# A hybrid encoder layer on 8 cores: per-head K, V and Q generation regrouped into two-phase slots

## The chip, the cores and the metric

The kernel runs on the eight cores of one Trainium2 chip. Each core works on its own quarter of one of the two sequences; no core waits for another. The metric is the device time of the slowest core, in microseconds.

## The reference

One encoder layer: a hybrid mixer (a bidirectional gated linear recurrence beside multi-head latent attention), a cross-attention to a short memory, and a convolutional feed-forward part. The change lies in the latent attention, which is cut to what matters here:

```python
q = (c_q @ w_uq).reshape(B_, S_, MLA_HEADS, QK_HEAD)          # 8 heads, 64 + 32 dims
kv = (c_kv @ w_ukv).reshape(B_, S_, MLA_HEADS, QK_NOPE + V_DIM)
k_nope, v = kv[..., :QK_NOPE], kv[..., QK_NOPE:]
k = jnp.concatenate([k_nope, k_rope_h], axis=-1)              # one rope key for all heads
q = rms_norm(q, q_norm)
k = rms_norm(k, k_norm)
# rotary on the last 32 dims of q and k, then softmax(q k^T * scale) v over all 8192 keys
```

## The kernel before, in words

A small scheduler (`Sched.op`) takes each operation in program order, appends it to the list of its engine (PE, ACT, DVE, POOL, SP), and works out which semaphore counts it has to wait for from the buffers that it reads and writes. Every engine runs its list in order. So the order in which the Python code calls `op` is the order on each engine, and nothing overtakes.

The stages follow each other with barriers: memory keys and values, the mixer's input projection with the recurrence, latent attention, output projection, cross-attention, feed-forward. In the attention a core has 2050 queries of its own (2048 and two halo rows), in five blocks of 410, and all 8192 keys, in 64 tiles of 128.

`do_head` (L1099) runs one head. For each of its five query blocks it loops over 64 key tiles plus a lookahead of two. In step t it issues the QK matmul of tile t (L1112) into one of PSUM banks 0 to 2, then the exponential of tile t-2 on ACT (L1120, with the key's norm as its scale) and the PV matmul of tile t-2 (L1122) into an accumulator bank (6 or 7). At the end of a block comes the reciprocal of the softmax sums (L1139); the block's remaining steps (L1144 to L1149) are put off to step 4 of the next block. While head h runs, the inputs of head h+1 are generated in the background: from step 10 on, in every seventh step, after the PV matmul, one unit of a list `bg` is taken and issued. That is eight units per block, 40 per head. K, V and Q tiles, and the key norms, are double buffered by head. `gen_units(h)` (L1096) gives the list: 16 K units, one final K unit, 16 V units and five Q units, 38 in all; the order of the list alone sets which block gets which kind. Blocks 1 and 2 of a head thus hold eight K units each, block 3 the final unit and seven V units, block 4 eight V units, block 5 one V unit and five Q units. The last head has none.

A K unit (`unit` in `kgen_units`, L994) handles 512 keys: one PE matmul (L997) into bank 3 or 4, its square on ACT (L1002), its copy with a gain on DVE (L1004), and then eight PE matmuls with one column each (L1012, L1014) that sum the squares over the partitions into bank 5 (`SSK`). The final unit turns these sums into norms (L1020 to L1023). A V unit (L1034) has four PE matmuls of 64 columns (L1041) and one DVE copy (L1045). A Q unit (L1053) has two PE matmuls for the query block (L1060), two for its rotated form (L1067), a square on ACT (L1074), and, through the helper `fm_rstd` (L426), one PE matmul that sums the squares (L432), a logarithm (L437) and an exponential (L440) on ACT; then five DVE operations (L1077 to L1091) apply norm, gain and rotation. It takes three banks of the pool 3, 4, 5.

For head 0 there is no attention to run beside, and `gen_units(0)` is issued on its own ahead of the first head (L1159), with banks 0 to 4.

Of the kernel before, what the change touches and what calls it, by code (L numbers as in the profile page):

```python
# [219 lines left out]
def _build(CH, dbg, stop, holder):  # L220
# [37 lines left out]
    with ExitStack() as st:  # L258
# [9 lines left out]
        def PS():  # L268
            pool = ps_pool[0]
            b = psum[pool[psi[0] % len(pool)]]  # L270
            psi[0] += 1
            return b
# [28 lines left out]
        def op(eng, fn, reads=(), writes=(), dma=None):  # L301
            return S.op(eng, fn, [b.r for b in reads], [b.r for b in writes], dma)
# [24 lines left out]
        def ppc(name, i=0, rows=slice(0, 128)):  # L327
            o, n = PPL[name]
            return PP.ap[rows, o + i:o + i + 1]
# [93 lines left out]
            else:  # L423
                op("dve", lambda e: e.tensor_copy(out=dst, in_=src), reads=[pb], writes=[dstT])

        def fm_rstd(sq_list, rows_out, n, dim, SCR):  # L426
            pb = PS()

            def mm(e):
                ins = None  # L430
                for i, (b, ap, rk, base) in enumerate(sq_list):
                    ins = e.matmul(pb.ap[0:rows_out, 0:n], lhsT=ONESB.ap[base:base + rk, 0:rows_out], rhs=ap,  # L432
                                   start=(i == 0), stop=(i == len(sq_list) - 1))
                return ins
            op("pe", mm, reads=[b for b, _, _, _ in sq_list] + [ONESB], writes=[pb])
            rb = SCR()
            op("act", lambda e: e.activation(out=rb.ap[0:rows_out, 0:n], in_=pb.ap[0:rows_out, 0:n], func=AF.Ln,  # L437
                                             scale=1.0 / dim, bias=c_eps[0:rows_out]),
               reads=[pb, CONST], writes=[rb])
            op("act", lambda e: e.activation(out=rb.ap[0:rows_out, 0:n], in_=rb.ap[0:rows_out, 0:n], func=AF.Exp,  # L440
                                             scale=-0.5), reads=[rb], writes=[rb])
            return rb
# [524 lines left out]
        def SCRB():  # L967
            b = scrB[sbi[0] % len(scrB)]
            sbi[0] += 1
            return b  # L970
# [15 lines left out]
        for kt_ in KT:  # L986
            op("dve", lambda e, kt_=kt_: e.tensor_copy(out=kt_.ap[64:96, :], in_=ETS.ap[64:96, :]), reads=[ETS], writes=[kt_])

        def kgen_units(h):
            kt = KT[h % 2]  # L990
            rk = RK[h % 2]
            units = []

            def unit(kb):  # L994
                c0 = kb * 512
                pk = PS()
                op("pe", lambda e: e.matmul(pk.ap[0:64, :], lhsT=WUKV.ap[:, h * 128:h * 128 + 64],  # L997
# [6 lines left out]
                op("dve", lambda e: e.tensor_scalar(out=kt.ap[0:64, c0:c0 + 512], in0=pk.ap[0:64, :],  # L1004
                                                    scalar1=ppc("gk", 0, slice(0, 64)), scalar2=None, op0=ALU.mult),
                   reads=[pk, PP, sq], writes=[kt])

                def mms(e):
                    ins = None
# [6 lines left out]
                    return ins  # L1016
                op("pe", mms, reads=[sq, ETS, ONESB], writes=[SSK])

            def final():
                op("dve", lambda e: e.tensor_scalar(out=rk.ap[:, 0:NKT], in0=SSK.ap[:, 0:NKT], scalar1=1.0, scalar2=96.0 * EPS,  # L1020
                                                    op0=ALU.mult, op1=ALU.add), reads=[SSK], writes=[rk])
                op("act", lambda e: e.activation(out=rk.ap[:, 0:NKT], in_=rk.ap[:, 0:NKT], func=AF.Ln), reads=[rk], writes=[rk])
                op("act", lambda e: e.activation(out=rk.ap[:, 0:NKT], in_=rk.ap[:, 0:NKT], func=AF.Exp, scale=-0.5),  # L1023
                   reads=[rk], writes=[rk])
            for kb in range(NKB):
                units.append((lambda kb=kb: unit(kb), [3, 4]))
            units.append((final, [3, 4]))
            return units

        def vgen_units(h):  # L1030
            vv = VV[h % len(VV)]
            vv3 = VV3[h % len(VV)]

            def unit(kb):  # L1034
                c0 = kb * 512
                pv = PS()

                def mmv(e):
# [6 lines left out]
                op("dve", lambda e: e.tensor_copy(out=vv3[:, kb * 4:(kb + 1) * 4, 0:64],  # L1045
                                                  in_=pv.ap[:, 0:256].rearrange("p (t c) -> p t c", c=64)),
                   reads=[pv], writes=[vv])
            return [(lambda kb=kb: unit(kb), [3, 4]) for kb in range(NKB)]

        def qgen_units(h):  # L1050
            qt = QT[h % 2]

            def unit(q0, n):  # L1053
                pq = PS()
                pr = PS()

# [7 lines left out]
                def mmr(e):  # L1064
# [8 lines left out]
                sq_ap = sq.ap.bitcast(BF16)  # L1073
                op("act", lambda e: e.activation(out=sq_ap[0:96, 0:n], in_=pq.ap[0:96, 0:n], func=AF.Square),  # L1074
                   reads=[pq], writes=[sq])
                rb = fm_rstd([(sq, sq_ap[0:96, 0:n], 96, 0)], 96, n, 96.0, SCRB)
                op("dve", lambda e: e.scalar_tensor_tensor(  # L1077
                    out=qt.ap[0:64, q0:q0 + n], in0=pq.ap[0:64, 0:n], scalar=ppc("gq", 0, slice(0, 64)), in1=rb.ap[0:64, 0:n],
                    op0=ALU.mult, op1=ALU.mult), reads=[pq, rb, PP], writes=[qt])
                e1 = SCRB()  # L1080
                e2 = SCRB()
                op("dve", lambda e: e.scalar_tensor_tensor(
                    out=e1.ap[64:96, 0:n], in0=pq.ap[64:96, 0:n], scalar=ppc("gq", 0, slice(64, 96)),
                    in1=TAB.ap[64:96, NOWN + q0:NOWN + q0 + n], op0=ALU.mult, op1=ALU.mult), reads=[pq, TAB, PP, sq], writes=[e1])
                op("dve", lambda e: e.scalar_tensor_tensor(
                    out=e2.ap[64:96, 0:n], in0=pr.ap[64:96, 0:n], scalar=ppc("gqr", 0, slice(64, 96)),
                    in1=TAB.ap[64:96, q0:q0 + n], op0=ALU.mult, op1=ALU.mult), reads=[pr, TAB, PP], writes=[e2])
                op("dve", lambda e: e.tensor_tensor(out=e1.ap[64:96, 0:n], in0=e1.ap[64:96, 0:n],
                                                    in1=e2.ap[64:96, 0:n], op=ALU.add),
                   reads=[e1, e2], writes=[e1])  # L1090
                op("dve", lambda e: e.tensor_tensor(out=qt.ap[64:96, q0:q0 + n], in0=e1.ap[64:96, 0:n],  # L1091
                                                    in1=rb.ap[64:96, 0:n], op=ALU.mult),
                   reads=[e1, rb], writes=[qt])
            return [(lambda q0=q0, n=n: unit(q0, n), [3, 4, 5]) for (q0, n) in qblocks]

        def gen_units(h):  # L1096
            return kgen_units(h) + vgen_units(h) + qgen_units(h)

        def do_head(h, bg):  # L1099
            kt = KT[h % 2]  # L1100
# [457 lines left out]
```

How the kernel before makes its waits and increments, by code:

```python
                def body(engobj, ops=ops, e=e):  # L106
                    for waits, fn, tok in ops:
                        for k, v in waits:
                            engobj.wait_ge(sems[k], v)
                        if fn is None:
                            continue
                        ins = fn(engobj)
                        if tok[0] == e:
                            ins.then_inc(sems[e], 1)
                        else:
                            ins.then_inc(sems[tok[0]], 16)
```

## Time and profile before

| what | value |
|---|---|
| median of 2 runs | 5332.92 us (5323.11 to 5342.74) |
| the profiled execution | 5340.04 us, span of its slowest core 5338.2 us |
| PE, DVE, ACT, POOL busy | 62%, 39%, 51%, 2% of the span |
| attention, first QK matmul to last block | 1811.4 to 3823.6 us |
| granted TensorE clock, mean of the slowest core | 0.678 |

All durations come from the profiled execution, on its slowest core. A busy time is the time in which an engine ran something; "idle before" is the time for which the engine stood still just ahead of an instruction, with what ended it. The granted clock is the share of full TensorE speed (2.4 GHz) over a stretch; at any moment it is full or half, or in some stretches of this run about 0.81.

### The profile page before, as it was taken

To read this page: it belongs to the slowest core of one execution; us is meant where nothing else is said; L and a number is where in the kernel's file an instruction comes from. 1 tells how busy PE (TensorE), PEld (TensorE's weight loads), DVE (VectorE), ACT (ScalarE), POOL (GpSimd) and SP (SyncE) were. 2 spreads that over 40 slices of the span, in tenths; PEclk is the share of its full clock that TensorE was granted. 3 is DMA by queue.
4 is the path that set the end of the run, shared out by engine and by line. 5 is a ranking of instruction groups with operands and counts; after the bars stand their busy time and mean duration, and the time that the engine had idled before them with its cause. 6 is when DMAs were issued, how large, how long until landed. Compare 5 with 4: busy or idle time off the path is not lost.

```text
span 5338.2 us, 54829 instructions; the slowest of 8 cores (5283.8 to 5338.2 us)
## 1 busy us (share of the span) xinstructions
PE 3334.2 (62%) x12941; PEld 1203.9 (23%) x13008; DVE 2101.1 (39%) x3299; ACT 2723.4 (51%) x4734; POOL 114.1 (2%) x194
## 2 busy tenths in 40 slices
PE   2333333434221688888898888889758444588887
PEld 1111111111110222222222222222112111233333
DVE  1555555545444312121212121121111333488888
ACT  1454444445444476868686868688700222233333
POOL 1000000000000000000000000000000000000000
PEclk6566666667555587878776867687655555677777
DMA  4001101000100000000000000000021000211111
GB/s 97 29 22 33 35 33 33 19 29 7 32 24 7 1 1 1 1 1 1 1 1 1 1 1 1 1 1 1 1 79 24 0 0 0 32 24 24 26 27 64
DMA packets 54846, 95.41 MB, mean 18 GB/s; under 512 B 8308, under 2 KB 32404, under 8 KB 54552
## 3 DMA queue, kind: packets, MB, share of 16 engines
q0 software_dynamic: 36400, 28.51, 3.8%
q1 hardware_dynamic: 18152, 63.40, 3.7%
q8 instruction: 134, 2.20, 0.2%
q14 instruction: 160, 1.31, 0.1%
HBM read 112.02 MB, written 8.39 MB: 23 GB/s over the span
## 4 chain that ended last, share of the span: by engine, by line
PE 48%; DVE 19%; ACT 15%; issue 13%; DMA 2%; POOL 1%; DVEq 1%; ACTq 0%; POOLq 0%; SPq 0%
PE ps L1122 15%; PE ps L1112 11%; DVE arena L678 3%; PE ps L661 3%; PE ps L1378 3%; DVE arena L406 3%; PE ps L1215 2%; PE ps L415 2%; DVE arena L1390 2%; DVE arena L1417 2%; ACT arena L1385 2%; ACT arena L1002 1%; DVE arena L1139 1%; ACT arena L1120 1%; PE ps L1413 1%
## 5 line engine op out<-in xcount | busy, mean ns | idle before, releaser
L1120 ACT ACTIVATE arena<-ps,arena 128x410 bf16<-128x410 f32 x2560 | 1395.7, 599 | 195.8 <-PE ps L1112 152.3
L1122 PE MATMUL ps<-arena 128*65 128x410 bf16 x2560 | 1069.0, 418 | 130.9 <-ACT arena L1120 85.3
L1112 PE MATMUL ps<-arena 96*128 96x410 bf16 x2560 | 1068.1, 423 | 5.1 <-DVE arena L1091 5.1
L1122 PEld LDWEIGHTS ps<-arena 128*65 128x65 bf16 x2560 | 301.4, 118 | 1134.1 <-issue 1123.3
L415 PE MATMUL ps<-arena 128*128 128x128 bf16 (+1 forms) x944 | 116.7, 301 | 599.2 <-DVE arena L406 599.2
L400 ACT ACTIVATE arena<-arena 128x1024 bf16<-128x1024 f32 (+2 forms) x118 | 124.5, 1055 | 571.0 <-issue 222.1
L1378 PE MATMUL ps<-arena 128*128 128x412 bf16 (+1 forms) x1760 | 376.9, 386 | 23.1 <-DMA arena<-w_up 17.0
L1004 DVE TENSOR_SCALAR arena<-ps,arena 64x512 bf16<-64x512 f32 x128 | 95.1, 743 | 693.0 <-ACT arena L1002 673.8
L689 PE MATMUL ps<-arena 128*128 128x512 bf16 (+1 forms) x88 | 47.8, 544 | 487.6 <-DVE arena L683 425.1
L1413 PE MATMUL ps<-arena 128*128 128x512 bf16 x682 | 221.8, 463 | 123.0 <-DVE arena L1401 95.7
L1385 ACT ACTIVATE arena<-ps,arena 128x410 f32<-128x410 f32 (+1 forms) x220 | 141.5, 682 | 304.3 <-PE ps L1378 304.1
L1112 PEld LDWEIGHTS ps<-arena 96*128 96x128 bf16 x2560 | 280.0, 110 | 69.8 <-issue 57.2
L1390 DVE SCALAR_TENSOR_TENSOR arena<-ps,arena 128x410 f32<-128x410 f32 (+1 forms) x440 | 273.8, 641 | 46.9 <-ACT arena L1385 23.2
L678 DVE SCALAR_TENSOR_TENSOR arena<-arena 128x512 f32<-128x512 f32 (+1 forms) x264 | 184.7, 700 | 206.7 <-ACT arena L674 186.7
L1417 DVE TENSOR_TENSOR arena<-arena,ps 128x512 f32<-128x512 f32 x352 | 229.2, 684 | 52.2 <-PE ps L1413 27.2
L432 PE MATMUL ps<-arena 128*128 128x512 bf16 (+4 forms) x152 | 61.1, 475 | 285.0 <-ACT arena L887 73.2
L1378 PEld LDWEIGHTS ps<-arena 128*128 128x128 bf16 x1760 | 189.2, 108 | 211.3 <-issue 38.0
L1139 DVE RECIPROCAL arena<-ps 1x410 f32<-1x410 f32 x40 | 108.7, 2718 | 321.4 <-PE ps L1122 321.4
L415 PEld LDWEIGHTS ps<-arena 128*128 128x128 bf16 (+1 forms) x944 | 89.4, 136 | 643.4 <-issue 643.4
L1045 DVE CAST arena<-ps 128x256 bf16<-128x256 f32 x128 | 54.6, 427 | 406.0 <-PE ps L1112 212.0
L406 DVE SCALAR_TENSOR_TENSOR arena<-arena 128x1024 bf16<-128x1024 f32 (+2 forms) x118 | 151.5, 1284 | 97.2 <-POOL arena L404 95.1
L1002 ACT ACTIVATE arena<-ps 64x512 bf16<-64x512 f32 x128 | 75.7, 591 | 193.4 <-PE ps L997 193.3
(193 smaller groups left out, 3943.6 us busy)
## 6 DMA issues: line engine op xcount, KB each, us to landing
arena<-xs SPq DMA_DIRECT2D x96, 512.0 KB, 22.8
arena<-w_up POOLq DMA_DIRECT2D x22, 512.0 KB, 5.7
out<-arena SPq DMA_DIRECT2D x16, 512.0 KB, 3.1
arena<-w_down POOLq DMA_DIRECT2D x11, 512.0 KB, 5.4
arena<-w_in POOLq DMA_DIRECT2D x8, 360.0 KB, 4.4
arena<-gvec SPq DMA_DIRECT2D x4, 512.0 KB, 5.8
arena<-w_mem_kv POOLq DMA_DIRECT2D x1, 2048.0 KB, 21.3
arena<-w_out POOLq DMA_DIRECT2D x2, 1024.0 KB, 24.3
```

The source lines that it names most:

```text
L406: op("dve", lambda e: e.scalar_tensor_tensor(out=hb.ap[0:n], in0=x_ap, scalar=rs, in1=gb.ap[0:n], op0=ALU.mult, op1=ALU.mult), reads=[xbuf ...
L415: ins = e.transpose(pbf[:, kc * 128:kc * 128 + n], hb.ap[0:n, kc * 128:(kc + 1) * 128], IDENT.ap[0:n, 0:n])
L678: op("dve", lambda e, xc=xc, ct=ct, cwo=cwo, tp=tp: e.scalar_tensor_tensor(out=xc.ap[:, 0:n], in0=XR3[:, ct, tp:tp + n], scalar=PP.ap[:, c ...
L1112: op("pe", lambda e, pb=pb, t=t: e.matmul(pb.ap[:, 0:n], lhsT=kt.ap[0:96, t * 128:(t + 1) * 128], rhs=qt.ap[0:96, q0:q0 + n], start=True, ...
L1120: op("act", lambda e, pb=pb, pt_=pt_, t=t: e.activation(out=pt_.ap[:, 0:n], in_=pb.ap[:, 0:n], func=AF.Exp, scale=rk.ap[:, t:t + 1]), read ...
L1122: op("pe", lambda e, pt_=pt_, t=t: e.matmul(po.ap[0:65, 0:n], lhsT=vv3[:, t, :], rhs=pt_.ap[:, 0:n], start=(t == 0), stop=(t == NKT - 1)), ...
L1139: op("dve", lambda e, rd=rd, po=po, n=n: e.reciprocal(out=rd.ap[64:65, 0:n], in_=po.ap[64:65, 0:n]), reads=[po], writes=[rd])
L1378: ins = e.matmul(pg.ap[:, 0:n + 2], lhsT=wu4[:, kc, s, jj * 128:(jj + 1) * 128], rhs=HNT3[:, kc, t0:t0 + n + 2], start=(kc == 0), stop=(kc ...
L1385: op("act", lambda e, c_=c_, pg=pg, wsrc=wsrc, wb=wb, bsrc=bsrc, bb=bb, n=n: e.activation(out=c_.ap[:, 0:n], in_=pg.ap[:, 1:n + 1], func=A ...
L1390: op("dve", lambda e, c_=c_, pg=pg, wsrc=wsrc, wb=wb, tp=tp, n=n: e.scalar_tensor_tensor(out=c_.ap[:, 0:n], in0=pg.ap[:, tp:tp + n], scala ...
L1413: ins = e.matmul(pb.ap[:, :], lhsT=at3[:, jj, o0:o0 + 128], rhs=wd3[:, jj, half * 512:(half + 1) * 512], start=(jj == 0), stop=(jj == GP - 1))
L1417: op("dve", lambda e, pb=pb, xt=xt, half=half: e.tensor_tensor(out=xt.ap[:, half * 512:(half + 1) * 512], in0=xt.ap[:, half * 512:(half + ...
```

## The change

The three lists become one list of slots. A K unit is cut in two: phase A (matmul, square, copy with gain) and phase B (the eight small matmuls). Slot i holds phase B of block i-1, phase A of block i, and the V unit of block i, in this order; slot 17 holds phase B of the last block alone, and the next one the final K step. A Q unit is cut likewise, into slots of their own: phase A has the four matmuls, the square and one of the DVE multiplies (that of the rotated form, into `e2`), phase B the rest. The sum of squares goes into the bank of the rotated product (`pbuf=pr`), so a Q unit takes two banks. 18 slots for K and V, an empty one only if their number is odd, and ten for Q: 28 in place of 38 units.

```diff
-        def fm_rstd(sq_list, rows_out, n, dim, SCR):
-            pb = PS()
+        def fm_rstd(sq_list, rows_out, n, dim, SCR, pbuf=None):
+            pb = pbuf if pbuf is not None else PS()
...
-        def kgen_units(h):
+        def gen_units(h):
...
-            def unit(kb):
+            def kgenA(kb):
...
                    reads=[pk, PP, sq], writes=[kt])
+                st[("k", kb)] = (sq, sq_ap)
+
+            def kgenB(kb):
+                c0 = kb * 512
+                sq, sq_ap = st[("k", kb)]
 
                 def mms(e):
...
                 op("pe", mms, reads=[sq, ETS, ONESB], writes=[SSK])
...
-            def unit(q0, n):
+            def qgenA(q0, n):
                 pq = PS()
                 pr = PS()
...
-                rb = fm_rstd([(sq, sq_ap[0:96, 0:n], 96, 0)], 96, n, 96.0, SCRB)
+                e2 = SCRB()
+                op("dve", lambda e: e.scalar_tensor_tensor(
+                    out=e2.ap[64:96, 0:n], in0=pr.ap[64:96, 0:n], scalar=ppc("gqr", 0, slice(64, 96)),
+                    in1=TAB.ap[64:96, q0:q0 + n], op0=ALU.mult, op1=ALU.mult), reads=[pr, TAB, PP], writes=[e2])
+                st[("q", q0)] = (pq, pr, sq, sq_ap, e2)
+
+            def qgenB(q0, n):
+                pq, pr, sq, sq_ap, e2 = st[("q", q0)]
+                rb = fm_rstd([(sq, sq_ap[0:96, 0:n], 96, 0)], 96, n, 96.0, SCRB, pbuf=pr)
...
-            return [(lambda q0=q0, n=n: unit(q0, n), [3, 4, 5]) for (q0, n) in qblocks]
-
-        def gen_units(h):
-            return kgen_units(h) + vgen_units(h) + qgen_units(h)
+
+            slots = []
+
+            def kslot(i):
+                if i >= 1:
+                    kgenB(i - 1)
+                if i < NKB:
+                    kgenA(i)
+                    vgen(i)
+            for i in range(NKB + 1):
+                slots.append((lambda i=i: kslot(i), [3, 4]))
+            slots.append((kfinal, [3, 4]))
+            if len(slots) % 2:
+                slots.append((lambda: None, [3, 4]))
+            for (q0, n) in qblocks:
+                slots.append((lambda q0=q0, n=n: qgenA(q0, n), [3, 4]))
+                slots.append((lambda q0=q0, n=n: qgenB(q0, n), [3, 4]))
+            return slots
```

## Rows read from the trace of the kernel before

**Rows 1.** The page, busy us of each engine, share of the span.

```profile
PE 3334.2 (62%) x12941; PEld 1203.9 (23%) x13008; DVE 2101.1 (39%) x3299; ACT 2723.4 (51%) x4734; POOL 114.1 (2%) x194
```

**Rows 2.** Windows: busy PE, PEld, DVE, ACT, POOL; granted clock; DMA.

```profile
2007.90:2066.40 58.50, 44.72 (x159) 13.32 (x156) 18.67 (x29) 43.34 (x80) 0.00 (x0) 0.80 0.00 1
...
2131.10:2192.70 61.60, 53.18 (x204) 18.03 (x203) 9.26 (x11) 39.97 (x73) 0.00 (x0) 0.69 0.00 1
2192.70:2230.40 37.70, 35.59 (x160) 10.88 (x159) 6.37 (x11) 34.38 (x67) 0.00 (x0) 0.89 0.00 1
...
3748.40:3786.10 37.70, 36.15 (x132) 9.07 (x131) 3.28 (x2) 34.93 (x65) 0.00 (x0) 0.78 0.00 1
...
1811.40:3823.60 2012.20, 1746.56 (x6829) 547.99 (x6829) 365.03 (x484) 1524.37 (x2830) 0.00 (x0) 0.76 0.00 1
```

**Rows 3.** Groups by line, 1811.4 to 3823.6 us: busy, mean ns, idle before.

```profile
L1002 ACT ACTIVATE arena<-ps 64x512 bf16<-64x512 f32 x112 | 66.2, 591 | 164.3 <-PE ps L997 164.3
...
L437 ACT ACTIVATE arena<-ps,arena 96x410 f32<-96x410 f32 x35 | 20.9, 598 | 23.0 <-PE ps L432 23.0
...
L1074 ACT ACTIVATE arena<-ps 96x410 bf16<-96x410 f32 x35 | 17.8, 508 | 50.1 <-PE ps L1060 48.7 <-PE ps L1067 1.4
```

**Rows 4.** Timeline of a K unit at full clock: start, duration, what, idle before.

```profile
2601.08 0.40 PE L997 MATMUL ps<-arena 128*64 128x512 bf16 x1
2601.58 0.59 ACT L1002 ACTIVATE arena<-ps 64x512 bf16<-64x512 f32 x1 [1.03 <-PE ps L997]
...
2602.31 0.16 PE L1012 MATMUL ps<-arena 64*128 64x1 bf16 x1 [0.83 <-ACT arena L1002]
...
2603.14 0.35 PE L1112 MATMUL ps<-arena 96*128 96x410 bf16 x1
...
2603.64 1.15 ACT L1120 ACTIVATE arena<-ps,arena 128x410 bf16<-128x410 f32 x2 [0.49 <-PE ps L1112]
```

**Rows 5.** Timeline: end of a K unit begun at half clock; another at half throughout.

```profile
2107.27 2.12 ACT L1120 ACTIVATE arena<-ps,arena 128x410 bf16<-128x410 f32 x4 [0.49 <-PE ps L1112]
...
3185.66 0.63 PE L997 MATMUL ps<-arena 128*64 128x512 bf16 x1
...
3186.39 0.59 ACT L1002 ACTIVATE arena<-ps 64x512 bf16<-64x512 f32 x1 [1.62 <-PE ps L997]
...
3188.68 1.29 ACT L1120 ACTIVATE arena<-ps,arena 128x410 bf16<-128x410 f32 x2 [0.73 <-PE ps L1112]
```

**Rows 6.** L997: the eight of block 2131.1:2192.7, and single ones in time.

```profile
L997 PE MATMUL ps<-arena x8: 403/597/636, 2139.6 to 2186.5; 128*64 128x512 bf16 x8
...
2595.37 0.40 PE L997 MATMUL ps<-arena 128*64 128x512 bf16 x1
...
3178.41 0.64 PE L997 MATMUL ps<-arena 128*64 128x512 bf16 x1
```

**Rows 7.** Timeline, ACT's part of one Q unit.

```profile
2295.41 0.51 ACT L1074 ACTIVATE arena<-ps 96x410 bf16<-96x410 f32 x1 [1.79 <-PE ps L1060]
...
2296.67 0.60 ACT L437 ACTIVATE arena<-ps,arena 96x410 f32<-96x410 f32 x1 [0.75 <-PE ps L432]
2297.36 0.54 ACT L440 ACTIVATE arena<-arena 96x410 f32<-96x410 f32 x1
```

**Rows 8.** Timeline of head 0's generation, PE and DVE.

```profile
1743.47 0.16 PE L1012 MATMUL ps<-arena 64*128 64x1 bf16 x1 [20.76 <-ACT arena L1002]
...
1744.36 0.64 PE L997 MATMUL ps<-arena 128*64 128x512 bf16 x1
...
1746.46 1.59 DVE L1004 TENSOR_SCALAR arena<-ps,arena 64x512 bf16<-64x512 f32 x2
...
1782.33 1.52 PE L1041 MATMUL ps<-arena 128*128 128x64 bf16 x24
...
1782.90 8.38 DVE L1045 CAST arena<-ps 128x256 bf16<-128x256 f32 x16 [0.17 <-PE ps L1041]
...
1789.30 0.89 PE L1060 MATMUL ps<-arena 128*96 128x410 bf16 x2 [0.16 <-DVE arena L1045]
```

More of the change, by code:

```diff
@@ L987, in _build @@
             op("dve", lambda e, kt_=kt_: e.tensor_copy(out=kt_.ap[64:96, :], in_=ETS.ap[64:96, :]), reads=[ETS], writes=[kt_])
-        def kgen_units(h):
+        def gen_units(h):
             kt = KT[h % 2]
             rk = RK[h % 2]
-            units = []
-            def unit(kb):
+            vv = VV[h % len(VV)]
+            vv3 = VV3[h % len(VV)]
+            qt = QT[h % 2]
+            st = {}
+            def kgenA(kb):
                 c0 = kb * 512
@@ L1017, in unit, with kfinal @@
                 op("pe", mms, reads=[sq, ETS, ONESB], writes=[SSK])
-            def final():
+            def kfinal():
                 op("dve", lambda e: e.tensor_scalar(out=rk.ap[:, 0:NKT], in0=SSK.ap[:, 0:NKT], scalar1=1.0, scalar2=96.0 * EPS,
@@ L1024, in final, with vgen @@
                    reads=[rk], writes=[rk])
[L1025 to L1034, printed above, removed]
+            def vgen(kb):
                 c0 = kb * 512
@@ L1047, in unit @@
                    reads=[pv], writes=[vv])
-            return [(lambda kb=kb: unit(kb), [3, 4]) for kb in range(NKB)]
-        def qgen_units(h):
-            qt = QT[h % 2]
-            def unit(q0, n):
+            def qgenA(q0, n):
                 pq = PS()
@@ L1080, in unit @@
                 e1 = SCRB()
-                e2 = SCRB()
                 op("dve", lambda e: e.scalar_tensor_tensor(
@@ L1084, in unit @@
                     in1=TAB.ap[64:96, NOWN + q0:NOWN + q0 + n], op0=ALU.mult, op1=ALU.mult), reads=[pq, TAB, PP, sq], writes=[e1])
-                op("dve", lambda e: e.scalar_tensor_tensor(
-                    out=e2.ap[64:96, 0:n], in0=pr.ap[64:96, 0:n], scalar=ppc("gqr", 0, slice(64, 96)),
-                    in1=TAB.ap[64:96, q0:q0 + n], op0=ALU.mult, op1=ALU.mult), reads=[pr, TAB, PP], writes=[e2])
                 op("dve", lambda e: e.tensor_tensor(out=e1.ap[64:96, 0:n], in0=e1.ap[64:96, 0:n],
```

## The prediction, made before the changed kernel was run

> **What bounds the kernel now.** The page comes first, for the shares: PE is busy for 62% of the span, ACT for 51%, DVE for 39% [rows 1]. No engine is full, so the bound has to be read by stage. The change touches only the attention stage (from the first QK matmul, at 1811.4 us, to the end of the last query block, at 3823.6 us) and the generation of head 0 just ahead of it. So I cut that stage at the starts of the reciprocal L1139, of which there is one at the end of each of the 40 query blocks, and read the windows [rows 2]. A block of the last head, which has no generation in it, takes 37.7 us for 64 key tiles (0.589 us per tile), with ACT busy for 34.9 us of it: ACT's exponentials are the bound, and PE follows. A block with V units takes the same 37.7 us, so a V unit costs nothing. A block with eight K units takes 61.6 us, and a block with one V and five Q units 58.5 us. Hence a K unit costs (61.6 - 37.7) / 8 = 3.0 us and a Q unit (58.5 - 37.7) / 5 = 4.2 us.
>
> Where do the 3.0 us go? ACT is busy for 40.0 us in the K block, only 5 us more than in a plain one; the rest is idle time. ACT takes its instructions in order, and a K unit puts its square (L1002) between two exponentials. The square waits for the K matmul L997, which PE reaches only after the PV matmul of the exponential just finished. The 112 squares of the stage wait 164.3 us, 1.47 us each [rows 3]: 1.03 us at full clock [rows 4], 1.62 us at half [rows 5]. Then come two exponentials whose scores are ready, and then ACT waits once more, 0.49 us at full clock [rows 4] and 0.73 or 0.49 us in two units that started at half [rows 5], because the next QK matmul stands behind the eight one-column matmuls L1012/L1014, and these have waited 0.83 us for the square [rows 4]. One K unit is thus 1.47 + 0.59 + about 0.53 = 2.6 us of ACT's time; the remaining 0.4 us is PE pacing the tiles while its granted clock is at half (mean 0.69 in the block, against 0.78 in the plain one and 0.89 in the V block) [rows 2].
>
> **The change part by part.**
>
> *K slots.* PE's order per slot was PV, L997, wait for the square, eight small matmuls, next QK. It becomes PV, the eight small matmuls of the slot before, L997, four V matmuls, next QK. The wait for the square goes: its data are seven tiles old. That wait is PE's, though, and ACT sets the pace. On ACT, the eight small matmuls now stand between the PV and L997, so the square waits longer by their length: from 2602.31 to 2603.14 us, 0.83 us [rows 4]. Nothing can hide this, as the square is next in ACT's queue, with two ready exponentials behind it. In return the second wait of ACT goes: after L997 the next QK has only four V matmuls ahead of it (some 0.25 us, from 1.52 us for six groups of four [rows 8]), and ACT has a square and two exponentials to do meanwhile, 1.57 us of work (2601.58 to 2603.15 us, where its wait begins [rows 4]). Late next is PV, which waits for an exponential that now ends later; PE has slack for that. Balance per slot: 0.83 - 0.49 = +0.34 us at full clock, 0.83 - 0.73 = +0.10 at half throughout. The unit whose clock changes on the way has the 0.49 again [rows 5], and at a mean clock of 0.69 that is the usual case, so I take a second wait of 0.53 and +0.30. 7 heads x 16 slots x 0.30 = +34 us. The bounds, +0.10 and +0.34, give +11 and +38.
>
> The Trainium skill, in "TensorE: Matmul & The Clock Gate", section "Back-to-back issue gap", gives a matmul of up to 64 columns a floor of about 25 ns from start to start. By that the eight would be an estimated 0.2 us, each slot would come out some 0.3 us better, and the 112 slots at about -33 us. The trace disagrees: each of the small matmuls has its own weight load, and eight take 0.83 us; the sum stays with that.
>
> *V units.* They ride in the K slots, on PE while it would wait and on DVE, which is busy for only 365 of 2012 us in the stage [rows 2]. They leave two blocks per head, and those become plain: 37.7 against 37.7 us, 0. If PE had no slack in the slot, they would cost 112 x 0.25 = 28 us; that is the upper bound.
>
> *The seventeenth K slot.* It holds eight small matmuls alone: 0.83 us of PE while ACT has two ready tiles (some 1.1 us), with PV and QK still to go. I put 0.5 us for it (between 0 and 0.83), times 7 heads: +3 us. The final step and its two short ACT instructions stay.
>
> *Q units.* One unit has two ACT waits: the square L1074 waits for PE (50.1 / 35 = 1.43 us), then the logarithm L437 waits for the sum matmul L432 (23.0 / 35 = 0.66 us) [rows 3]. In phase B the sum matmul runs at once, as its square is a slot old, but the logarithm now follows an exponential in ACT's queue, so it waits for a whole trip of its own: PV, one matmul, and the way back. That is the wait of phase A less one of its two matmuls (0.17 us at full clock, 0.33 at half): 1.43 - 0.25 = 1.18 us. ACT pays 1.18 in place of 0.66, +0.52 us per unit; 35 units give +18 us. Bounds: 0, if the trip is as short as now, and +0.7 us (1.79 - 0.33 - 0.75, the two waits of a unit near the slow end [rows 7]), or +25. The bank pool shrinks from three to two, and the sum goes into the bank of the rotated product, which the moved DVE multiply has emptied seven tiles earlier: no wait.
>
> *Head 0's generation.* Here no attention runs beside it, and splitting does pay. Now each K unit is serial: from 1743.47 to 1782.33 us, 38.9 us for 16 units; V follows until 1789.30 us; Q until the first QK at 1811.4 us [rows 8]. After, PE is the limit for K and V together: 0.89 us for eight small matmuls (1743.47 to 1744.36), about 0.45 for L997 (0.64 as it is timed alone, which would make 3 us more), 0.25 for V, so 16 x 1.6 + 0.9 = 26.5 us, where DVE needs 1.59 / 2 + 8.38 / 16 = 1.3 us per slot and is hidden [rows 8]. K and V end near 1771 us in place of 1789.3: -18 us. Q's phases run back to back as before (0 to -3 us), and the table load of the final step, hidden by V now, comes in the way of the first square (+1). I take -18, between -14 and -21.
>
> No DMA is moved or added, and the queues of SP and POOL have nothing in this stage.
>
> **Sum.** +34 + 0 + 3 + 18 - 18 = +37 us on the profiled execution, 5340.0 us (span 5338.2 and 1.8 around it): 5377. The median of the runs shown is 5332.9, 7.1 lower, so the forecast is 5370 us.
>
> **Rivals.**
>
> *The clock stays up in the K and Q slots (faster).* PE's idle time is cut into shorter pieces and it gets V's columns as well. Slots at full clock throughout are there now: L997 to L997 takes 5.71 us, against (2186.5 - 2139.6) / 7 = 6.70 in one block and 7.25 at half [rows 4 to 6]. With +0.34 a slot would be 6.05: -0.65 x 112 = -73 us. A Q unit would be 1.03 + 0.51 + 0.86 + 1.14 = 3.5 us (waits as the square's at full clock [rows 4], work as in [rows 7]) against 4.2, and its 14 tiles would take (5.71 - 1.03 - 0.59 - 0.49) / 7 = 0.51 in place of 0.59 us each: -1.8 x 35 = -63. With +3 and -18: -151, or 5182 us. For it: plain and V blocks do hold a higher clock. Against it: the longest run of PE without wide matmuls stays, since the small ones and the wait for the exponential behind the square both remain, only in another order. 0.12.
>
> *The added wait is swallowed.* The average slot of 6.70 us lies between 5.71 and 7.25, and the clock rises and falls within it. If 0.3 us more per slot let it spend as much more time at full clock, K would neither gain nor lose, nor Q: +3 - 18 = -15, or 5318 us. 0.18.
>
> *The clock stays at half in the slots (slower).* A later square moves PE's idle time into stretches that are now dense enough for the clock to rise. This decides once most K slots are as long as those at half clock: 7.25 + 0.10 = 7.35, +0.65 x 112 = +73 us. Q: +0.7, and 14 tiles at (7.25 - 1.62 - 0.59 - 0.73) / 7 = 0.62 in place of 0.59 us: +1.1 x 35 = +39. With +3 and -18: +97, or 5430 us; with the upper bound of V, 5458. For it: the mean clock in K blocks is already 0.69. 0.14.
>
> *How the numbers follow.* The forecast has 0.56, at 5335 to 5400 by its own bounds. The range, 5300 to 5435 us, holds it, the swallowed case and most of the slower one; what it leaves out is the fast-clock rival and the tail of the slow one, some 0.2. About 2% (107 us) is what a measurement of this kernel tells from no change: below 5226 lies more than half of the first rival, above 5440 half of the last, so faster 0.07, within 0.86, slower 0.07.
>
> **What would show it.** Right: the square's idle time rises from 1.47 to about 2.3 us; the third exponential after it no longer waits; L1012 waits for no square; the logarithm's idle time goes to about 1.2 us; K blocks take about 64 us at a clock near 0.69; the last block of each head is plain at about 37.7 us; head 0's generation takes some 71 us in place of 89. Wrong: K blocks under 60 us or a clock there above 0.8 or under 0.6; a K slot whose square waits no longer than now; a Q pair under 4 us.

## The result, and the profile after

The changed kernel takes 5344.74 us (median of 22 runs, 5338.82 to 5384.41); the kernel before took 5317.19 us in 21 runs beside it. The ratio is 1.0052, with a 95% interval of 1.0038 to 1.0066: 0.5% slower, some 28 us. The forecast was 5370 us, 37 us slower on the profiled execution. The sign and the size came out. Of the terms behind them, V's and that of head 0's generation did not; their errors cancel, so it is luck that the sum comes this close.

The profiled execution took 5355.7 us; its spans are 5324.4 to 5353.6 us by core. The rows of before are of core 2, so the rows here are of core 2 too (span 5324.4 us), except the first, which is from the page, of core 5. Each of the two profiled executions has four cores, 0 to 3 (core 2 among them) before and 4 to 7 after, that ran some stretches at a granted clock of 0.81 and took longer for it, so the table has the other four cores, called undisturbed below, beside the mean of all eight. All sums are worked out from the starts of the K matmuls, the QK matmuls and the reciprocals in each core's trace.

| stretch, mean over cores, us | before, all | after, all | before, cores 4 to 7 | after, cores 0 to 3 | predicted difference |
|---|---|---|---|---|---|
| head 0's generation, first K matmul to first QK | 89.0 | 90.0 | 89.0 | 90.0 | -18 |
| heads 0 to 6 | 1805.5 | 1829.4 | 1795.9 | 1826.2 | +55 |
| - of it per head: the two K blocks (heads 1 to 6) | 125.3 | 128.0 | 124.9 | 127.9 | +4.8 |
| - of it per head: the three other blocks (heads 1 to 6) | 133.4 | 133.9 | 132.4 | 133.6 | +3.0 |
| head 7, nothing generated | 187.2 | 185.0 | 185.5 | 185.0 | 0 |

In the changed code the K matmul is L1000 (was L997), its square L1005 (L1002), the small matmuls L1020 and L1022 (L1012, L1014), the V matmuls L1041, QK L1126, the exponential L1134, PV L1136, the Q matmuls L1056 and L1063, Q's square L1070 and the moved multiply L1073. The helper's sum L432 and logarithm L437 keep their lines.

The page's line of busy times, which answers [rows 1]: PE's share falls by a point, the others stand.

```profile
PE 3284.4 (61%) x13008; PEld 1167.4 (22%) x13008; DVE 2091.2 (39%) x3299; ACT 2705.8 (51%) x4734; POOL 113.9 (2%) x194
```

The windows of four of head 1's five blocks, which answer [rows 2]; the last number but two is the granted clock.

```profile
2064.80:2128.60 63.80, 51.97 (x227) 17.83 (x228) 11.92 (x19) 40.23 (x73) 0.00 (x0) 0.76 0.00 1
2128.60:2192.80 64.20, 55.91 (x235) 19.23 (x234) 11.88 (x19) 40.00 (x73) 0.00 (x0) 0.66 0.00 1
2192.80:2244.80 52.00, 42.97 (x154) 13.13 (x153) 12.74 (x19) 39.19 (x76) 0.00 (x0) 0.80 0.00 1
...
2291.10:2327.50 36.40, 33.78 (x130) 8.71 (x128) 3.30 (x3) 33.57 (x65) 0.00 (x0) 0.95 0.01 1
```

The second K block took 61.6 us at a clock of 0.69 [rows 2] and takes 64.2 us at 0.66. The plain block, the last, takes 36.4 us at 0.95, not 37.7 at 0.78. ACT's idle time, by line over the attention, answers [rows 3]:

```profile
L1134 ACT ACTIVATE arena<-ps,arena 128x410 bf16<-128x410 f32 x2560 | 1372.3, 597 | 148.3 <-PE ps L1126 103.6 <-PE ps L1136 6.3 <-ACT arena L1134 0.2
L1005 ACT ACTIVATE arena<-ps 64x512 bf16<-64x512 f32 x112 | 66.1, 590 | 231.5 <-PE ps L1000 229.4 <-PE ps L1041 2.1
L437 ACT ACTIVATE arena<-ps,arena 96x410 f32<-96x410 f32 x35 | 20.9, 597 | 30.9 <-PE ps L432 30.9
```

The square now waits 231.5 / 112 = 2.07 us where it waited 1.47, the logarithm 30.9 / 35 = 0.88 us where it waited 0.66. PE's part of one K slot, in order of time, answers [rows 4, 5]:

```profile
2166.64 0.40 PE L1000 MATMUL ps<-arena 128*64 128x512 bf16 x1
2166.97 0.29 PE L1041 MATMUL ps<-arena 128*128 128x64 bf16 x4
2167.10 0.34 PE L1126 MATMUL ps<-arena 96*128 96x410 bf16 x1
2168.47 0.33 PE L1136 MATMUL ps<-arena 128*65 128x410 bf16 x1 [1.03 <-ACT arena L1134]
2168.64 0.34 PE L1126 MATMUL ps<-arena 96*128 96x410 bf16 x1
...
2169.13 0.55 PE L1126 MATMUL ps<-arena 96*128 96x410 bf16 x1
...
2172.64 0.17 PE L1020 MATMUL ps<-arena 64*128 64x1 bf16 x1
...
2173.47 0.40 PE L1000 MATMUL ps<-arena 128*64 128x512 bf16 x1
```

The slot is 2173.47 - 2166.64 = 6.83 us. Eight small matmuls take 0.83 us (2172.64 to 2173.47) and none waits for a square any more. But PE stands still for 1.03 us ahead of the PV that follows the square on ACT, and soon after it a QK takes 0.55 us in place of 0.34: the clock has gone from 2.4 to 1.2 GHz. ACT's part of the same slot:

```profile
2167.14 0.59 ACT L1005 ACTIVATE arena<-ps 64x512 bf16<-64x512 f32 x1 [2.19 <-PE ps L1000]
2167.63 4.16 ACT L1134 ACTIVATE arena<-ps,arena 128x410 bf16<-128x410 f32 x7
2173.97 0.59 ACT L1005 ACTIVATE arena<-ps 64x512 bf16<-64x512 f32 x1 [2.18 <-PE ps L1000]
```

Seven exponentials follow the square without the wait that [rows 4] had ahead of the third. They come 4.16 / 7 = 0.59 us apart, as PE at half clock serves them.

Head 0's generation, PE alone, answers [rows 8]:

```profile
1738.78 0.16 PE L1020 MATMUL ps<-arena 64*128 64x1 bf16 x1 [20.25 <-ACT arena L1005]
...
1740.23 0.40 PE L1041 MATMUL ps<-arena 128*128 128x64 bf16 x4
1741.24 0.16 PE L1020 MATMUL ps<-arena 64*128 64x1 bf16 x1 [0.61 <-ACT arena L1005]
...
1777.47 0.92 PE L1056 MATMUL ps<-arena 128*96 128x410 bf16 x2
...
1785.97 0.55 PE L432 MATMUL ps<-arena 96*96 96x410 bf16 x1 [3.45 <-DVE arena L1073]
...
1791.68 0.54 PE L432 MATMUL ps<-arena 96*96 96x410 bf16 x1 [3.80 <-DVE arena L1073]
...
1807.79 1.19 PE L1126 MATMUL ps<-arena 96*128 96x410 bf16 x3 [4.59 <-DVE arena L1091]
```

K and V end at 1777.47 us, 38.7 us after the first small matmul at 1738.78; before, K took 38.9 and V 7.0 us more. Q then takes 30.3 us to the first QK where it took 22.1 (1789.30 to 1811.4). What the slots save, Q gives back.

### The profile page after: what moved, and what is told of

It reads as the page before. It is cut to its first block, busy times and chain, and to the rows that moved or that the text cites. A ratio compares the mean times of both kernels' runs of the same rounds, so it can differ in the third digit from the quotient of the medians.

```text
span 5353.6 us, 54625 instructions; the slowest of 8 cores (5324.4 to 5353.6 us)
## 1 busy us (share of the span) xinstructions
PE 3284.4 (61%) x13008; PEld 1167.4 (22%) x13008; DVE 2091.2 (39%) x3299; ACT 2705.8 (51%) x4734; POOL 113.9 (2%) x194
## 4 chain that ended last, share of the span: by engine, by line
PE 46%; DVE 19%; ACT 16%; issue 13%; DMA 2%; POOL 1%; DVEq 1%; ACTq 0%; POOLq 0%; SPq 0%
PE ps L1136 15%; PE ps L1126 10%; PE ps L661 3%; ACT arena L1134 3%; DVE arena L678 3%; DVE arena L1404 3%; DVE arena L406 3%; ACT arena L1399 2%; PE ps L1427 2%; PE ps L1229 2%; PE ps L415 2%; DVE arena L1431 2%; POOL arena L404 1%; PE ps L1226 1%; ACT arena L718 1%
## 5 line engine op out<-in xcount | busy, mean ns | idle before, releaser
L1134 ACT ACTIVATE arena<-ps,arena 128x410 bf16<-128x410 f32 x2560 | 1380.3, 599 | 153.9 <-PE ps L1126 109.4
L1136 PE MATMUL ps<-arena 128*65 128x410 bf16 x2560 | 1054.6, 412 | 253.3 <-ACT arena L1134 225.4
L1126 PE MATMUL ps<-arena 96*128 96x410 bf16 x2560 | 1057.8, 419 | 4.6 <-DVE arena L1091 4.6
L1136 PEld LDWEIGHTS ps<-arena 128*65 128x65 bf16 x2560 | 299.3, 117 | 1306.4 <-issue 1306.3
L1392 PE MATMUL ps<-arena 128*128 128x412 bf16 (+1 forms) x1760 | 319.0, 339 | 73.1 <-DVE arena L1404 54.5
L689 PE MATMUL ps<-arena 128*128 128x512 bf16 (+1 forms) x88 | 47.7, 542 | 487.9 <-DVE arena L683 423.3
L1126 PEld LDWEIGHTS ps<-arena 96*128 96x128 bf16 x2560 | 281.8, 110 | 66.7 <-issue 61.7
L432 PE MATMUL ps<-arena 128*128 128x512 bf16 (+4 forms) x152 | 60.1, 468 | 279.3 <-ACT arena L887 73.2
L1392 PEld LDWEIGHTS ps<-arena 128*128 128x128 bf16 x1760 | 167.8, 98 | 224.8 <-issue 100.7
L1005 ACT ACTIVATE arena<-ps 64x512 bf16<-64x512 f32 x128 | 75.7, 591 | 257.0 <-PE ps L1000 254.6
L661 PE MATMUL ps<-arena 128*128 128x512 bf16 (+1 forms) x704 | 186.3, 431 | 0.0
```

Of the source, the lines that this page charges most:

```text
L661: ins = e.matmul(pb.ap[:, 0:n], lhsT=WIN3[:, kc, ct * 128:(ct + 1) * 128], rhs=HT3[:, kc, 0:n], start=(kc == 0), stop=(kc == 7))
L1126: op("pe", lambda e, pb=pb, t=t: e.matmul(pb.ap[:, 0:n], lhsT=kt.ap[0:96, t * 128:(t + 1) * 128], rhs=qt.ap[0:96, q0:q0 + n], start=True, ...
L1134: op("act", lambda e, pb=pb, pt_=pt_, t=t: e.activation(out=pt_.ap[:, 0:n], in_=pb.ap[:, 0:n], func=AF.Exp, scale=rk.ap[:, t:t + 1]), read ...
L1136: op("pe", lambda e, pt_=pt_, t=t: e.matmul(po.ap[0:65, 0:n], lhsT=vv3[:, t, :], rhs=pt_.ap[:, 0:n], start=(t == 0), stop=(t == NKT - 1)), ...
L1392: ins = e.matmul(pg.ap[:, 0:n + 2], lhsT=wu4[:, kc, s, jj * 128:(jj + 1) * 128], rhs=HNT3[:, kc, t0:t0 + n + 2], start=(kc == 0), stop=(kc ...
```

## The experiments

**Phase B last in the slot.** Theory: the eight small matmuls cost because they stand ahead of the K matmul, for which ACT waits.

```diff
             def kslot(i):
-                if i >= 1:
-                    kgenB(i - 1)
                 if i < NKB:
                     kgenA(i)
                     vgen(i)
+                if i >= 1:
+                    kgenB(i - 1)
```

> The changed kernel with phase B moved behind phase A and V in each K slot, nothing else. Theory (the eight small matmuls ahead of the K matmul lengthen ACT's wait): the square's mean idle time falls from 2.06 to about 1.3 us, the third exponential still hardly waits, a K slot takes 6.1 to 6.3 us in place of 6.84, and head 0's K part some 26 us in place of 38.7: about 90 us less than the changed kernel, ratio to the kernel before 0.987. Rival (the change of the clock between full and half sets the slot's length): slots stay at 6.8 us, only head 0 gains 12 us, ratio 1.003.

Measured: 5146.53 us, ratio 0.968 (0.9665 to 0.9695). The direction holds, but the gain is far larger than the 0.83 us per slot allow. Head 1's K blocks, and its timeline:

```profile
2033.90:2086.30 52.40, 46.64 (x227) 17.02 (x228) 11.90 (x18) 38.19 (x73) 0.00 (x0) 0.92 0.01 1
2086.30:2136.10 49.80, 47.85 (x236) 17.99 (x235) 11.90 (x19) 38.03 (x73) 0.00 (x0) 0.91 0.00 1
```

```profile
2105.82 0.59 ACT L1005 ACTIVATE arena<-ps 64x512 bf16<-64x512 f32 x1 [1.01 <-PE ps L1000]
...
2110.44 0.40 PE L1000 MATMUL ps<-arena 128*64 128x512 bf16 x1
...
2110.94 0.59 ACT L1005 ACTIVATE arena<-ps 64x512 bf16<-64x512 f32 x1 [1.01 <-PE ps L1000]
...
2112.37 0.33 PE L1136 MATMUL ps<-arena 128*65 128x410 bf16 x1 [0.18 <-PE ps L1126]
```

The square waits 1.01 us instead of 2.19, and a slot takes 5.12 us instead of 6.83. The K block's clock is 0.91 instead of 0.66: with the small matmuls in the time in which ACT does the square, PE no longer stands still for 1.03 us ahead of PV, and its clock stays at 2.4 GHz for most of the block. Head 0's K part, from the first small matmul to the first Q matmul, takes 29.6 us (26 expected) in place of 38.7. In the attention two things changed at once, so the next run keeps the order and gives PE more to do, to move the clock.

**PE kept busy, order as changed.** Three matmuls of 448 columns, whose result nobody reads, stand behind V in each K slot of heads 1 to 7; this kernel does work that the others don't.

```diff
                     vgen(i)
+                    if h > 0:
+                        def fill(e):
+                            for _ in range(3):
+                                ins = e.matmul(SSK.ap[:, 64:512], lhsT=WUKV.ap[:, 0:128], rhs=CKVN.ap[:, 0:448],
+                                               start=True, stop=True)
+                            return ins
+                        op("pe", fill, reads=[WUKV, CKVN], writes=[SSK])
```

> The changed kernel with three idle matmuls of 448 columns added behind V in each K slot of heads 1 to 7 (their result is not used). Theory (half clock is what stretches the slot from 6.0 to 6.84 us, and columns on PE keep it up): the granted clock of K blocks goes from about 0.7 to over 0.85 and a slot to about 6.0 us; 112 slots give -90 us, ratio to the kernel before 0.988. Rival (ACT's wait alone counts, the clock only accompanies it): slots at 6.8 us or longer, the added matmuls cost 0 to 40 us, ratio 1.005 to 1.013.

Measured: 5238.94 us, ratio 0.9853 (0.9835 to 0.987), faster with more work. One slot:

```profile
2130.63 0.73 PE L1106 MATMUL ps<-arena 128*128 128x448 bf16 x3
2130.66 0.59 ACT L1005 ACTIVATE arena<-ps 64x512 bf16<-64x512 f32 x1 [1.85 <-PE ps L1000]
...
2131.89 0.33 PE L1143 MATMUL ps<-arena 128*65 128x410 bf16 x1 [0.35 <-ACT arena L1141]
...
2136.61 0.59 ACT L1005 ACTIVATE arena<-ps 64x512 bf16<-64x512 f32 x1 [1.85 <-PE ps L1000]
```

PE's standstill shrinks from 1.03 to 0.35 us, and all matmuls of the slot are at full clock; head 1's second K block has a granted clock of 0.94:

```profile
2114.90:2170.70 55.80, 50.58 (x260) 19.22 (x259) 11.90 (x18) 37.58 (x73) 0.00 (x0) 0.94 0.00 1
```

The square waits 1.85 us: 1.03 [rows 4] + 0.83, the sum of the prediction to within 0.01. The slot takes 5.95 us, 0.83 more than with phase B last. So the changed kernel's 6.83 us are 5.12 + 0.83 for the small matmuls ahead of K + 0.88 for the clock. The mean slots of the three runs, over all K slots and cores, are 6.84, 6.02 and 5.24 us, so 0.82 for the clock and 0.78 for the order; times 112 that is 92 + 88 = 180 us. The K blocks of seven heads are 179 us shorter with phase B last than in the changed kernel. Heads 0 to 6 are 193 us shorter (1829.4 to 1636.7); the rest is in the third block, which has the seventeenth slot.

**One half of the change at a time.** First K and V in slots, Q whole as before (the old Q units, added back, are left out here):

```diff
-            for (q0, n) in qblocks:
-                slots.append((lambda q0=q0, n=n: qgenA(q0, n), [3, 4]))
-                slots.append((lambda q0=q0, n=n: qgenB(q0, n), [3, 4]))
-            return slots
+            return slots + qgen_units(h)
```

> The changed kernel with its K and V slots, but Q units whole as before. Theory (the split of Q costs ACT a second trip): Q units cost 4.1 us again in place of about 4.8, and in head 0 3.6 in place of 5.5, some 21 + 8 us less than the changed kernel, ratio to the kernel before 1.000. Rival (the K slots alone carry the loss): as the changed kernel, 1.005.

Measured: 5327.02 us, ratio 1.0021 (1.0012 to 1.0031). Then Q split, the K units of before (added back, left out here too), and two V units to a slot:

```diff
-            for i in range(NKB + 1):
-                slots.append((lambda i=i: kslot(i), [3, 4]))
-            slots.append((kfinal, [3, 4]))
+            vu = vgen_units(h)
+            slots = kgen_units(h)
+            for i in range(0, len(vu), 2):
+                slots.append((lambda i=i: (vu[i][0](), vu[i + 1][0]()), [3, 4]))
```

> The changed kernel's two-phase Q slots with K units as before; V units go two to a slot, so that all fits in the 40 slots. Theory (the split of Q costs a second trip): 21 us in heads 1 to 7 and 8 in head 0 over the kernel before, ratio 1.005; K blocks at 61.6 us as before. Rival (the K slots alone carry the loss): 1.000.

Measured: 5335.19 us, ratio 1.0033 (1.002 to 1.0046). Each ratio lies between its theory and its rival, so both halves carry part of the loss. The two excesses, +11 and +18 us, each known to some 5 to 7 us, add to +29, where the whole change has +28. In the first run, the windows of head 1's second K block and its plain fourth block, then ACT's waits for square and logarithm:

```profile
2122.60:2187.10 64.50, 56.20 (x235) 19.25 (x234) 11.90 (x18) 39.62 (x73) 0.00 (x0) 0.66 0.00 1
...
2245.40:2281.30 35.90, 33.85 (x132) 8.84 (x131) 3.29 (x2) 33.53 (x65) 0.00 (x0) 0.95 0.00 1
```

```profile
L1051 ACT ACTIVATE arena<-ps 64x512 bf16<-64x512 f32 x112 | 66.1, 590 | 236.8 <-PE ps L1046 231.9 <-PE ps L1087 4.8
L437 ACT ACTIVATE arena<-ps,arena 96x410 f32<-96x410 f32 x35 | 20.9, 598 | 22.2 <-PE ps L432 22.2
```

The square's long wait comes with the K slots (236.8 us) and the logarithm's (22.2 us here, 31.0 us in the second run) with the split of Q. In the first run the fourth and fifth blocks of a head are plain and take 35.8 and 36.0 us (means), where the two V blocks of before, one of them with the final step in it, took 37.9 and 36.9 on the undisturbed cores: some 3.0 us a head less. The third block, with the seventeenth slot, the final step and the five Q units, takes 59.3 us, 1.7 more than the last block of before with its one V and five Q units (57.6). Head 0's generation takes 83 us in the first and 97 us in the second: the slots save 6 us there, the split of Q costs 8.

**A bank of its own for head 0's Q sum.** Theory: L432 waits for the DVE multiply because it reuses the bank that this multiply reads.

```diff
-                rb = fm_rstd([(sq, sq_ap[0:96, 0:n], 96, 0)], 96, n, 96.0, SCRB, pbuf=pr)
+                rb = fm_rstd([(sq, sq_ap[0:96, 0:n], 96, 0)], 96, n, 96.0, SCRB, pbuf=pr if h else None)
```

> The changed kernel with one edit: in head 0's generation the sum of squares of a Q unit has a bank of its own again, in place of the bank of the rotated product. Theory (the reused bank ties the sum to the DVE multiply e2, which stands behind the unit before on DVE): the wait of L432 for DVE goes, a Q unit falls from 5.48 to some 3.6 us and head 0's generation from 90 to some 81 us. Rival (DVE's own order sets the pace, the bank has no part in it): L432 waits as long for something else and the generation stays at 89 to 91 us. The whole time moves by 0.2% at most either way.

Measured: head 0's generation takes 82.3 us (mean of eight cores) in place of 90.0; the whole, 5376.29 us in the one run, says nothing at this size. What ended PE's idle time before the five L432 of head 0 (us, times), first in this kernel, then in the changed one:

```profile
  DVE arena L1085: 6.7, 4
```

```profile
  DVE arena L1073: 14.4, 4
```

The wait for the multiply into `e2` (L1073) is gone, and half of the time with it; a Q unit falls from 5.48 to between 3.4 and 3.8 us. What is left is a bank too: with three of five banks to a unit, the sum gets that of the unit before's `pq`, which L1085 reads. Theory held.

**ACT's part three steps late.** The order with phase B last, but square, copy, logarithm and what follows are issued three steps after their matmuls:

```diff
+                def kl():
+                    op("act", lambda e: e.activation(out=sq_ap[0:64, 0:512], in_=pk.ap[0:64, :], func=AF.Square),
+                       reads=[pk], writes=[sq])
...
+                later(kl)
...
+                    if t >= 13 and (t - 13) % 7 == 0:
+                        while late:
+                            late.pop(0)()
```

> The slot order of the run before (phase A, V, then the old phase B), and ACT's and DVE's part of each phase issued three steps later, when its matmul has long been done. Theory (ACT's wait is the trip over PE, and whatever PE does in one step beyond ACT's lookahead of two exponentials is waited for, whoever is named): the square no longer waits (0 in place of 1.07 us), but K matmul, V and eight small matmuls, some 1.9 us, stand in one step ahead of the next QK, against some 1.1 us of exponentials that ACT has ready, so an exponential waits some 0.8 us instead; the K slot stays at 5.0 to 5.2 us and the ratio to the kernel before lies at 0.955 to 0.97, with only the Q units a little better. Rival (the square's wait alone is what a slot loses): slots of some 4.3 us, seven heads at some 1420 us, ratio about 0.93.

Measured: 5179.3 us, ratio 0.972 (0.9687 to 0.9753), not better than 0.968. ACT in one slot:

```profile
2136.68 0.58 ACT L1019 ACTIVATE arena<-ps 64x512 bf16<-64x512 f32 x1
2137.16 3.09 ACT L1152 ACTIVATE arena<-ps,arena 128x410 bf16<-128x410 f32 x6
2141.68 0.60 ACT L1152 ACTIVATE arena<-ps,arena 128x410 bf16<-128x410 f32 x1 [1.43 <-PE ps L1144]
2142.18 0.58 ACT L1019 ACTIVATE arena<-ps 64x512 bf16<-64x512 f32 x1
```

The square's wait is zero, as both theories had it, and the wait stands whole ahead of an exponential, as the first said: 1.43 us, not the 0.8 it put there, so a slot takes 5.50 us, not 5.0 to 5.2; the mean slot, with those at half clock, takes 5.83 us. PE's work in one step, K matmul, V and eight small ones, is what ACT waits for, whichever instruction is at the head of its queue. Some K blocks also fell to half clock again (61.2 us at 0.65 for head 1's first).

**Work spread over the slot.** Each unit is cut by step: K matmul in step 0, V in 1, square in 3, four small matmuls each in steps 5 and 6, Q alike; in head 0's generation a unit's phase B follows the next unit's phase A.

```diff
+                return {0: s_pk, 1: lambda: vgen(kb), 3: s_sq, 5: lambda: s_sum(0, 2), 6: lambda: s_sum(2, 4)}
...
+                    if t >= 10 and (t - 10) % 7 in cur:
+                        with_pool([3, 4], cur[(t - 10) % 7])
```

> Each K, V and Q unit spread over the seven steps of its slot: K matmul in step 0, V in step 1, square and copy in step 3, four small matmuls each in steps 5 and 6; Q alike; head 0's generation with phase B of a unit behind phase A of the next. Theory: no step gives PE more than ACT has ready, nothing on ACT waits for the trip, and PE has no long gaps, so the clock stays up: K slots of some 4.3 us, K blocks of 42 to 45 us, a head of 202 to 205 us, seven heads 1415 to 1440 us, head 0's generation 68 to 72 us, the whole some 4920 to 4950 us, ratio 0.925 to 0.935. Rival (the loss is the work itself, or the clock, and not the order): seven heads stay near 1640 us and the ratio near the 0.968 of the run with phase B last.

Measured: 5091.73 us (six runs, 5060.35 to 5130.64), ratio 0.9562 (0.951 to 0.9613): faster than both kernels, but some 60% of the gain expected. Heads 0 to 6 take 1560 us, not 1415 to 1440, and head 0's generation 77.3 us, not 68 to 72. ACT in one slot:

```profile
2082.19 0.60 ACT L1169 ACTIVATE arena<-ps,arena 128x410 bf16<-128x410 f32 x1 [0.41 <-PE ps L1161]
...
2083.07 0.60 ACT L1169 ACTIVATE arena<-ps,arena 128x410 bf16<-128x410 f32 x1 [0.28 <-PE ps L1161]
...
2083.86 0.60 ACT L1169 ACTIVATE arena<-ps,arena 128x410 bf16<-128x410 f32 x1 [0.19 <-PE ps L1161]
...
2084.36 0.58 ACT L1013 ACTIVATE arena<-ps 64x512 bf16<-64x512 f32 x1
```

Every step that gets small matmuls, and the one with the K matmul, is followed by a wait; together 0.88 us of a 5.15 us slot (the next square begins at 2089.51). At full clock a step of PE is a QK and a PV, 0.35 us, and one of ACT some 0.53 us, so PE gains only some 0.18 us per step on ACT, and four small matmuls (0.42 us) in one step are already too many. Two in each of four steps is the next run; the one beside it also puts off the end of a query block:

```diff
-                return {0: s_pk, 1: lambda: vgen(kb), 3: s_sq, 5: lambda: s_sum(0, 2), 6: lambda: s_sum(2, 4)}
+                return {0: s_pk, 1: lambda: vgen(kb), 2: s_sq, 3: lambda: s_sum(0, 1), 4: lambda: s_sum(1, 2),
+                        5: lambda: s_sum(2, 3), 6: lambda: s_sum(3, 4)}
...
-                DEFER = 4
+                DEFER = 8
```

> The spread version cut finer: K matmul in step 0, V in step 1, square and copy in step 2, two small matmuls in each of steps 3 to 6; the four matmuls of a Q unit in four steps of one slot, square, sum and the rest in steps of the next. Theory (at full clock PE gains some 0.18 us per step on ACT's 0.52 us, and what a step gives PE beyond that is waited for at once: 0.41, 0.28 and 0.19 us after the steps with four small matmuls, and after the K matmul, in the run before): two small matmuls are some 0.21 us, the waits all but go, K slots fall from 5.16 to 4.3 to 4.5 us, K blocks to some 43 to 45 us, seven heads from 1558 to 1460 to 1490 us, ratio 0.937 to 0.943. Rival (PE's whole work per slot is the bound, however it is cut): slots stay at 5.1 to 5.2 us and the ratio at 0.956.

> The same with one number more: the end of a query block is put off to step 8 of the next in place of step 4, since its ACT copy waits for the reciprocal on DVE (2.7 us), 56.4 us over the 40 blocks in the changed kernel. Theory: that wait goes, with what ACT then waits for behind it, some 1.4 to 2.5 us per block, 55 to 100 us less than the run beside it, ratio 0.921 to 0.930. Rival (the wait moves to the exponentials, as PE is late anyway): no difference between the two.

Measured: 5037.04 us, ratio 0.9475 (0.9462 to 0.9488), and 4997.44 us, 0.9408 (0.9395 to 0.9421). Slots fell to 4.79 us, between theory (4.3 to 4.5) and rival; heads 0 to 6 of the finer version take 1520 us, not 1460 to 1490. Head 0's generation takes 85.6 us in both, 8 us more than in the run before; the cause is open. ACT and PE of the finer version:

```profile
2089.50 0.58 ACT L1013 ACTIVATE arena<-ps 64x512 bf16<-64x512 f32 x1
2089.98 1.56 ACT L1163 ACTIVATE arena<-ps,arena 128x410 bf16<-128x410 f32 x3
2091.79 2.60 ACT L1163 ACTIVATE arena<-ps,arena 128x410 bf16<-128x410 f32 x4 [0.25 <-PE ps L1155]
```

```profile
2086.68 0.34 PE L1165 MATMUL ps<-arena 128*65 128x410 bf16 x1
2086.95 0.17 PE L1026 MATMUL ps<-arena 64*128 64x1 bf16 x1
2087.06 0.17 PE L1028 MATMUL ps<-arena 32*128 32x1 bf16 x1
2087.17 0.35 PE L1155 MATMUL ps<-arena 96*128 96x410 bf16 x1
...
2087.83 0.35 PE L1155 MATMUL ps<-arena 96*128 96x410 bf16 x1
```

In the four steps with a pair of small matmuls the exponentials come 2.60 / 4 = 0.65 us apart, since a step of PE takes 0.66 us (2087.17 to 2087.83): the pair adds 0.21 us, and the PV ahead of it holds PE for 0.27 us (2086.68 to 2086.95), not for the 0.17 us after which a QK may follow (2168.47 to 2168.64 in the changed kernel's slot above). There PE is the bound at full clock, so the rival is right for these steps. The put-off end is worth 40 us where 55 to 100 were expected; ACT's copy still waits for the reciprocal for 28.0 us in the 40 blocks. This is the fastest version that was run.

## Why the prediction was right, and which steps failed

**The reading of the bound held.** ACT's order and its trips over PE set the time. The square's wait grew, the third exponential's wait went, the small matmuls wait for nothing: all three as the K step had them.

**The K term: +34 predicted, about +21 measured.** The two K blocks grew by 3.0 us a head on the undisturbed cores, 21 us in seven; there the mean slot, from square to square, went from 6.62 to 6.83 us, +0.21 us instead of +0.30. The step that was mis-sized is the square's wait, 0.60 us longer and not 0.83. The K matmul used to meet a half clock (median 0.597 us of the block's eight [rows 6]) and mostly has it no more (median 0.403 of the same eight), as the small matmuls run ahead of it and the clock is back by then. The third exponential's wait went whole, 0.51 us where 0.53 was put. Those two alone would make +0.09; the four exponentials after it wait 0.36 us together in place of 0.27, as PE serves them at half clock, which the sum did not have. At full clock the added 0.83 is exact, as the kept-busy run shows. The rival with the added wait swallowed is out, as the mean slot did grow, and so is the one with the clock at half, which had slots of 7.35 us.

**The V term: 0 predicted, some -20 measured.** The step that failed is the sentence that a V block takes as long as a plain one. Both numbers were 37.7 us, but the plain block was read in the last head at a clock of 0.78 and the V block at 0.89 [rows 2], with the final step in it. On an undisturbed core of the kernel before, a block of eight V units alone reads:

```profile
2216.10:2252.90 36.80, 34.01 (x164) 11.00 (x163) 6.71 (x10) 34.08 (x65) 0.00 (x0) 0.95 0.00 1
```

The mean of such blocks is 36.9 us at 0.95, where plain blocks at 0.95 take 36.0 to 36.5, so eight V units did cost some 0.6 us. The mean plain block of the changed kernel is 36.0 us, against 37.9 and 36.9 for the two V blocks: 2.8 us a head, 20 in seven. About 1 us a head of it is the final step, which moves to the third block and is paid there. Two windows are comparable only at one clock, and that number stood beside them.

**The 17th slot and Q: +21 predicted, about +28 measured.** The three other blocks grew by 1.1 us a head in all, 8 in seven; with V's -20 taken out, Q, the 17th slot and the final step that moved are at about +28. The run with K and V alone in slots puts 12 of it (1.7 us a head) on the 17th slot and the final step, where 3 was predicted for the slot. From that run to the changed kernel the three blocks grow by 2.5 us a head, so the split of Q costs +17, where +18 was predicted. That size came out by luck: the logarithm's wait is only half of it, 0.88 us and not 1.18, +8 us in 35 units. The other half is in the exponentials of these blocks, which wait 9.4 us a head in place of 8.1, +9 us in seven; the sum had nothing for them.

**Head 0: -18 predicted, +1 measured.** Two steps failed. "PE is the limit for K and V together" took the order B(i-1), A(i), V(i) for a pipeline. Beside attention seven tiles lie between A and B; here B(i) is the next thing on PE after V(i), and it waits 0.61 us for the square of A(i). Only V's 7.0 us went. The run with phase B last shows that cause: there A(i) and V(i) stand between A(i-1) and B(i-1), and K and V take 29.6 us, which is the prediction's 26.5 with the 3 us more that it named for a K matmul of 0.64 us. And "Q's phases run back to back as before" overlooked the reused bank: in the attention the moved multiply has long read it, here it stands behind the unit before on DVE, and L432 waits 3.45 to 3.80 us. The run with its own bank shows that cause: 8 us.

**The sum.** On the undisturbed cores the terms come to +21 - 20 + 12 + 17 + 1 = +31 us, where +37 was predicted. Against the prediction they are off by -13, -20, +9, -1 and +19: the sum was right because these cancel, not because each was.

**The clock.** The rival in which the clock stays up had 0.12 and named 5182 us. It did not come, for the reason given against it: the wait for the exponential behind the square remains. But its mechanism is real, and the order of two calls decides it: with phase B behind A, 5146.53 us were measured. The Trainium skill, in "TensorE: Matmul & The Clock Gate", section "A second HAM failure mode: psum-queue depth-cycling", says that short idle times of PE between groups of matmuls can make its clock swing between the levels. The trace agrees: the longest standstill of PE in a K slot is 1.03 us (median) in the changed kernel, where the clock swings, and 0.35 and 0.09 us in the two versions in which it stays. Whether the standstill decides it, or how much PE does in the whole slot, these runs do not separate: the kept-busy run changes both.

## What to carry to other kernels

When work is put beside a stage that another engine paces, ask what that engine waits for at the head of its queue, and put nothing ahead of it; at full clock a slot with the same eight matmuls was 0.83 us longer with them ahead of the K matmul than with them behind it. A version that gives PE work during its forced standstill can win twice, as the clock then stays up. And a pipeline that is cut in two phases needs something between the phases wherever it runs: where nothing stood between them, in head 0, the K part stayed at 38.7 us, and with the next K matmul and V between them it fell to 29.6.

## What was unexpected of the hardware

Useless work made the kernel faster: three dummy matmuls per slot, 0.73 us of PE, brought a slot from 6.83 to 5.95 us, as the granted clock of head 1's second K block went from 0.66 to 0.94. And a small matmul can cost more than one with more columns: the one-column matmuls, each with its own weights, start 0.104 us apart (0.83 / 8), while V's four matmuls of 64 columns, with weights of their own too, take 0.13 us together (2166.97 to 2167.10 in the changed kernel's slot). No run here shows why. Four pairs in four steps cost PE more than eight in a row, as each pair adds some 0.1 us behind the PV ahead of it.
